# A four-layer decoder trunk on eight cores: column-half sums, alternating banks, reordered first loads, fewer waits

### What is the reference?

```python
def rmsnorm(x, g):
    return x * lax.rsqrt(jnp.mean(x * x, axis=-1, keepdims=True) + EPS) * g

for layer in range(4):
    h = rmsnorm(x, g_norm[layer])
    a_u, a_v, a_gate, q, k, v, b_gate, gate_logits = jnp.split(h @ w_in[layer], splits, axis=-1)
    y_a = chunked_spatial_gating(gelu(a_u), gelu(a_v), w_s[layer], b_s[layer], g_v[layer]) * silu(a_gate)
    y_b = dilated_attention(q, k, v) * silu(b_gate)      # patterns (128,1), (512,4), (2048,16)
    g_a, g_b = jnp.split(sigmoid(gate_logits), 2, axis=-1)
    merged = g_a * (y_a @ w_proj_a[layer]) + g_b * (y_b @ w_proj_b[layer])
    x = x + merged @ w_out[layer]
return rmsnorm(x, g_final)
```

### Which lines change?

The sums put the two halves of a block's 512 columns into partitions 0 to 63 and 64 to 127 of the bank, each by matmuls of 64 output rows and 256 columns; Exp spreads the result over 128 partitions again. In `a2_u`, `a2_g` and `a2_m` every set of four blocks takes the other four banks. The weights lie in DRAM chunk by chunk, 8 KB in a row for each partition; their loads begin after the first half of x block 0 has landed, and ScalarE's queue issues the loads of the later blocks of x. The first rows of v run over four banks, channel tile by channel tile, and come ahead of the second block's sums. A wrapper drops every wait on a semaphore value that the same engine has already waited for.

```diff
+        self.LNV = [self.at(vy + 24576 + i * 1024, [256], F32) for i in range(2)]
...
+def weight_order():
+
     chunks = []
     for l in range(NL):
-        w_in = lambda base, j: d["w_in"][l, :, base + j * WCOLS: base + (j + 1) * WCOLS]
-        sq = lambda name, j: d[name][l, :, j * WCOLS:(j + 1) * WCOLS]
+        w_in = lambda base, j: ("w_in", l, base + j * WCOLS)
...
-        chunks += [sq("w_o", j) for j in range(4)] * 2
+        chunks += [sq("w_o", j) for j in range(4)]
+    return chunks
...
+def weight_chunks(d):
+
+    place = {key: i for i, key in enumerate(weight_order())}
+    chunks = []
+    for l in range(NL):
+        mine = [key for key in weight_order() if key[1] == l]
+        for key in mine + mine[-4:]:
+            chunks.append(d["w"][place[key]])
...
+class Queue:
+
+
+    def __init__(self, eng):
+        self.eng = eng
+        self.passed = {}
+
+    def wait_ge(self, semaphore, value):
+        if self.passed.get(semaphore.name, 0) < value:
+            self.passed[semaphore.name] = value
+            self.eng.wait_ge(semaphore, value)
...
 def tensor_program(eng, m, ps, sem, v, n_chunks):
+    eng = Queue(eng)
...
-            i = mm(ps[bank][:, :], m.ONES, m.SQ[s % 2][ct], ct == 0, ct == 7)
+            for h in range(2):
+                i = mm(ps[bank][64 * h:64 * h + 64, 0:256], m.ONES[:, 0:64], m.SQ[s % 2][ct][:, 256 * h:256 * h + 256],
+                       ct == 0, ct == 7)
...
+    def first_rows(n0, s, c0, banks):
+
+        if n0 == 0:
+            v_weights[0:2] = [acquire(), acquire()]
+        for r in range(4):
+            begin(("v", 0, c0, 4 * s + r), banks[r])
+        for ct in range(8):
+            eng.wait_ge(sem["ht"], s * 8 + ct + 1)
+            for r in range(4):
+                i = 4 * s + r
+                for j in range(2):
+                    ins = mm(ps[banks[r]][:, j * 256:(j + 1) * 256], m.HT[:, ct, i * 128:(i + 1) * 128],
+                             v_weights[2 * c0 + j][:, ct, :], ct == 0 and j == 0, ct == 7)
+                if ct == 7:
+                    end(("v", 0, c0, i), ins)
+
     eng.wait_ge(sem["ones"], 1)
     stats(0, 0, 2)
+    first_rows(0, 0, 0, (4, 5, 6, 7))
+    v_rows(0, 4, 8, (0, 1, 4, 5))
     stats(0, 1, 3)
-    v_rows(0, 0, 8)
+    first_rows(8, 1, 0, (6, 7, 0, 1))
     stats(0, 2, 2)
-    v_rows(0, 8, 13)
+    v_rows(0, 12, 15)
     stats(0, 3, 3)
-    v_rows(0, 13, 32)
+    v_rows(0, 15, 32)
...
         def a2_u(g):
             w = a2_weight("u", g)
+            bs = next_banks()
             for s in range(4):
-                project(("u", l, g, s), s, w, (g % 2) * 128, s)
+                project(("u", l, g, s), bs + s, w, (g % 2) * 128, s)
             if g % 2:
...
+        bankset[0] = 0
...
-        bankset[0] = 4
...
-        act(rs, rs, AF.Ln).then_inc(sem["lnv"], 1)
+        ln = m.LNV[s % 2]
+        act(ln, ln, AF.Ln).then_inc(sem["lnv"], 1)
         eng.wait_ge(sem["lnv"], n + 1)
-        act(rs, rs, AF.Exp, -0.5).then_inc(sem["rstd"], 1)
+        for h in range(2):
+            for r in range(2):
+                ins = act(rs[64 * r:64 * r + 64, 256 * h:256 * h + 256], ln[64 * h:64 * h + 64, :], AF.Exp, -0.5)
+        ins.then_inc(sem["rstd"], 1)
...
+    def load_x(s):
+        for c0 in (0, 4):
+            eng.dma_start(out=m.XT[:, c0:c0 + 4, s * 512:(s + 1) * 512],
+                          in_=d["x"][c0 * 128:(c0 + 4) * 128, s * 512:(s + 1) * 512].rearrange("(c p) t -> p c t", p=128)
+                          ).then_inc(sem["xs"][2 * s + c0 // 4], 16)
+
     def block_squares(l, s):
         for ct in range(8):
             squares(l, s, ct)
 
     block_squares(0, 0)
     rstd(0, 0)
+    load_x(1)
+    v_rows(0, 0, 2)
+    load_x(2)
+    v_rows(0, 2, 6)
     block_squares(0, 1)
+    load_x(3)
+    v_rows(0, 6, 8)
     rstd(0, 1)
-    v_rows(0, 0, 4)
     block_squares(0, 2)
-    v_rows(0, 4, 8)
+    v_rows(0, 8, 12)
     rstd(0, 2)
-    v_rows(0, 8, 10)
     block_squares(0, 3)
-    v_rows(0, 10, 14)
+    v_rows(0, 12, 14)
     rstd(0, 3)
     v_rows(0, 14, 32)
...
+        if l * 4 + s >= 2:
+            eng.wait_ge(sem["rstd"], l * 4 + s - 1)
+        eng.tensor_scalar(out=m.LNV[s % 2], in0=ps[bank][:, 0:256], scalar1=1.0 / D, scalar2=EPS,
                           op0=ALU.mult, op1=ALU.add).then_inc(sem["evac"][bank], 1)
...
     variance(0, 0)
     norm(0, 0)
+    v_rows(0, 0, 8)
     variance(0, 1)
-    norm(0, 1, 0, 4)
-    v_rows(0, 0, 2)
-    norm(0, 1, 4, 8)
-    v_rows(0, 2, 8)
+    norm(0, 1)
+    v_rows(0, 8, 12)
     variance(0, 2)
-    v_rows(0, 8, 10)
     norm(0, 2, 0, 4)
-    v_rows(0, 10, 12)
+    v_rows(0, 12, 14)
     norm(0, 2, 4, 8)
-    v_rows(0, 12, 14)
     variance(0, 3)
...
+    eng.wait_ge(sem["xs"][0], 16)
     for i, w in enumerate(chunks):
         if i >= NSLOT:
             eng.wait_ge(sem["pe"], v.freed[i - NSLOT])
-        eng.dma_start(out=m.W[i % NSLOT], in_=w.rearrange("(kt p) f -> p kt f", p=128)).then_inc(sem["w"][i % NSLOT], 16)
+        eng.dma_start(out=m.W[i % NSLOT], in_=w.rearrange("p (kt f) -> p kt f", kt=8)).then_inc(sem["w"][i % NSLOT], 16)
         if i == NSLOT - 1:
+            eng.wait_ge(sem["xs"][7], 16)
...
-    for s in range(4):
-
-        if s == 1:
-            eng.wait_ge(sem["w"][0], 16)
-            eng.wait_ge(sem["w"][1], 16)
-        if s == 2:
-            eng.wait_ge(sem["w"][2], 16)
-            eng.wait_ge(sem["w"][3], 16)
-        for c0 in (0, 4):
-            eng.dma_start(out=m.XT[:, c0:c0 + 4, s * 512:(s + 1) * 512],
-                          in_=blocks(d["x"], c0, c0 + 4, s)).then_inc(sem["xs"][2 * s + c0 // 4], 16)
+    for c0 in (0, 4):
+        eng.dma_start(out=m.XT[:, c0:c0 + 4, 0:512], in_=blocks(d["x"], c0, c0 + 4, 0)).then_inc(sem["xs"][c0 // 4], 16)
...
+    for i, (name, l, c) in enumerate(weight_order()):
+        w[i] = source[name][l, :, c:c + WCOLS].reshape(8, 128, WCOLS).transpose(1, 0, 2)
+    w = w.reshape(len(weight_order()), 128, 8 * WCOLS)
```

More of the change, by code:

```diff
@@ L170, in far_queries @@
     return queries.rearrange("p (e x m) -> p x e m", e=queries.shape[1] // 256, x=8)[:, x, :, :]
-def weight_chunks(d):
+def weight_order():
     chunks = []
     for l in range(NL):
-        w_in = lambda base, j: d["w_in"][l, :, base + j * WCOLS: base + (j + 1) * WCOLS]
-        sq = lambda name, j: d[name][l, :, j * WCOLS:(j + 1) * WCOLS]
+        w_in = lambda base, j: ("w_in", l, base + j * WCOLS)
+        sq = lambda name, j: (name, l, j * WCOLS)
         chunks += [w_in(5120, j) for j in range(4)]
@@ L207, in __init__, with matmul, activation, tensor_tensor @@
         self.freed = []
+class Queue:
[6 more added lines that the diff above has]
+            self.eng.wait_ge(semaphore, value)
+    def matmul(self, out, **operands):
+        return self.eng.matmul(out, **operands)
+    def activation(self, **operands):
+        return self.eng.activation(**operands)
+    def tensor_tensor(self, **operands):
+        return self.eng.tensor_tensor(**operands)
+    def tensor_scalar(self, **operands):
+        return self.eng.tensor_scalar(**operands)
+    def scalar_tensor_tensor(self, **operands):
+        return self.eng.scalar_tensor_tensor(**operands)
+    def tensor_copy(self, **operands):
+        return self.eng.tensor_copy(**operands)
+    def memset(self, out, value):
+        return self.eng.memset(out, value)
+    def dma_start(self, **operands):
+        return self.eng.dma_start(**operands)
 def tensor_program(eng, m, ps, sem, v, n_chunks):
+    eng = Queue(eng)
     state = dict(chunk=0)
@@ L261, in tensor_program, with v_rows @@
     v_weights = []
-    def v_rows(l, n0, n1):
+    def v_rows(l, n0, n1, banks=None):
         for n in range(n0, n1):
@@ L270, in v_rows @@
                 eng.wait_ge(sem["ht"], (l * 4 + i // 4 + 1) * 8)
-            bank = 4 + n % 4
+            bank = 4 + (n + (2 if l else 0)) % 4
+            if banks:
+                bank = banks[n - n0]
             begin(("v", l, half, i), bank)
@@ L567, in a2_g @@
             w = a2_weight("g", g)
+            bs = next_banks()
             for s in range(4):
-                project(("g", l, g, s), 4 + s, w, (g % 2) * 128, s)
+                project(("g", l, g, s), bs + s, w, (g % 2) * 128, s)
             if g % 2:
@@ L576, in a2_m @@
                 eng.wait_ge(sem["wsm"], l + 1)
+            bs = next_banks()
             for s in range(4):
-                begin(("m", l, g, s), s)
+                begin(("m", l, g, s), bs + s)
                 for c4 in range(4):
-                    ins = mm(ps[s][:, c4 * 128:(c4 + 1) * 128], m.VN[:, g, s * 4 + c4, :], m.WSM[:, g, :], True, True)
+                    ins = mm(ps[bs + s][:, c4 * 128:(c4 + 1) * 128], m.VN[:, g, s * 4 + c4, :], m.WSM[:, g, :], True, True)
                 end(("m", l, g, s), ins)
+        bankset[0] = 0
         a2_u(0)
@@ L591, in tensor_program @@
                 a2_g(g + 1)
-        bankset[0] = 4
         def ya_ready():
             for s in range(4):
```

(22 more changed lines are left out.)

### What did one profiled run look like?

The page is one execution under the profiler, slowest core; times in us unless marked ns, Lnnn a source line. Parts: engine busy times, 40 slices in busy tenths (PEclk is TensorE's granted clock), DMA queues, the critical chain, the costliest instruction groups (busy, mean ns, idle before and its releaser), DMA issues.

```text
span 3172.1 us, 61965 instructions; the slowest of 8 cores (3164.9 to 3172.1 us)
## 1 busy us (share of the span) xinstructions
PE 3087.6 (97%) x21223; PEld 1741.8 (55%) x21536; DVE 1704.3 (54%) x2717; ACT 1458.5 (46%) x2253; POOL 183.2 (6%) x214
## 2 busy tenths in 40 slices
PE   5999999999999999999999999999999999999998
PEld 4656447444665545644475654664447665475443
DVE  4588324643568722564358872257344885236635
ACT  3488416322268832531227872353132886154213
POOL 0000000000000000000000000000010000000000
PEclk9999999999999999999999999999999999999999
DMA  7645233324564533322455542233346554233235
GB/s 183 130 105 103 47 40 41 41 31 57 99 134 97 94 54 41 41 34 34 60 116 116 110 95 33 34 41 41 40 61 141 102 107 80 34 41 41 28 40 146
DMA packets 432441, 230.94 MB, mean 73 GB/s; under 512 B 192656, under 2 KB 422416, under 8 KB 432144
## 3 DMA queue, kind: packets, MB, share of 16 engines
q0 software_dynamic: 216608, 109.39, 26.9%
q1 hardware_dynamic: 215536, 117.56, 14.1%
HBM read 302.73 MB, written 33.55 MB: 106 GB/s over the span
## 4 chain that ended last, share of the span: by engine, by line
PE 94%; DVE 2%; DMA 2%; issue 2%; ACT 1%; DVEq 0%; POOL 0%; ACTq 0%; SPq 0%; POOLq 0%
PE ps L229 94%; DVE arena L912 1%; DMA arena<-w_in 1%; ACT arena L650 1%; DMA arena<-x 1%; DVE arena L886 0%; POOL arena L1208 0%; DVEq L1338 0%; DVE arena L895 0%; DVEq L903 0%; ACTq L654 0%; ACTq L842 0%; SPq L1227 0%; DVEq L906 0%; DVEq L890 0%
## 5 line engine op out<-in xcount | busy, mean ns | idle before, releaser
L229 PE MATMUL ps<-arena 128*128 128x512 bf16 (+5 forms) x21223 | 3087.6, 309 | 72.2 <-ACT arena L650 40.1
L229 PEld LDWEIGHTS ps<-arena 128*128 128x128 bf16 (+1 forms) x21536 | 1741.8, 99 | 1417.7 <-issue 153.4
L650 ACT ACTIVATE arena<-ps 128x512 bf16<-128x512 f32 (+4 forms) x1536 | 1082.0, 724 | 1424.0 <-PE ps L229 1369.7
L886 DVE TENSOR_TENSOR arena<-ps,arena 128x512 bf16<-128x512 f32 (+2 forms) x768 | 518.8, 689 | 762.0 <-PE ps L229 712.7
L886 DVE TENSOR_TENSOR arena<-arena 128x1024 bf16<-128x1024 bf16 (+5 forms) x936 | 567.1, 625 | 292.1 <-ACT arena L650 269.7
L650 ACT ACTIVATE arena<-arena 128x512 bf16<-128x512 f32 (+2 forms) x432 | 264.3, 634 | 173.6 <-DVE arena L886 127.5
L1208 POOL DMA_DIRECT2D arena<-w_in x144 | 126.1, 878 | 1919.0 <-PE ps L229 1918.1
L886 DVE TENSOR_TENSOR ps<-ps,arena 128x512 f32<-128x512 f32 x128 | 79.8, 692 | 129.5 <-PE ps L229 129.5
L962 DVE CAST arena<-ps 128x512 bf16<-128x512 f32 x128 | 88.6, 692 | 59.0 <-PE ps L229 58.2
L912 DVE SCALAR_TENSOR_TENSOR arena<-arena 128x512 bf16<-128x512 f32 (+1 forms) x160 | 108.0, 746 | 5.3 <-ACT arena L650 5.3
L930 DVE CAST arena<-ps 128x512 bf16<-128x512 f32 x64 | 43.9, 687 | 113.7 <-PE ps L229 113.7
(11 more groups left out here) (11 smaller groups left out, 34.0 us busy)
## 6 DMA issues: line engine op xcount, KB each, us to landing
arena<-w_in POOLq DMA_DIRECT2D x144, 512.0 KB, 7.4
arena<-vd SPq DMA_DIRECT2D x224, 192.0 KB, 4.5
vd<-arena SPq DMA_DIRECT2D x128, 192.0 KB, 2.0
arena<-w_o POOLq DMA_DIRECT2D x32, 512.0 KB, 5.8
arena<-vd SPq DMA_DIRECT2D x128, 96.0 KB, 4.6
arena<-vd SPq DMA_DIRECT2D x32, 384.0 KB, 6.3
arena<-x SPq DMA_DIRECT2D x8, 1024.0 KB, 12.6
arena<-w_pb POOLq DMA_DIRECT2D x16, 512.0 KB, 5.7
```

What stands on the lines that cost most here:

```text
L229: return eng.matmul(out, lhsT=lhsT, rhs=rhs, start=start, stop=stop, skip_group_check=True)
L650: return eng.activation(out=out, in_=in_, func=func, scale=scale)
L886: return eng.tensor_tensor(out=out, in0=a, in1=b, op=op)
```

### What were the times without the change?

| | before |
|---|---|
| median of 3 runs | 3269.04 us (3173.11 to 3330.02) |
| profiled execution | 3173.72 us |
| its span, slowest core | 3172.1 us (cores 3164.9 to 3172.1), clock 0.998 on every core |
| TensorE busy | 3087.6 us, 97% |
| VectorE, ScalarE busy | 1704.3 us, 1458.5 us |
| chain that ended last | TensorE 94%, VectorE 2%, DMA 2%, issue 2% |
| weight chunk, 512 KB written | 7.4 us from issue to landing |
| TensorE busy in 0 to 20, 20 to 40 us | 4.28 us, 3.53 us |
| TensorE busy in 40 to 60, 60 to 80 us | 19.95 us, 19.95 us |
| TensorE busy in the last 32 us | 18.39 us |

### What happened to the run time?

New time over old: 0.9841, so faster.

| | before | changed |
|---|---|---|
| median | 3221.1 us of 4 (3173.11 to 3330.02) | 3123.12 us of 4 (3122.01 to 3307.35) |
| undisturbed executions | 3173.11, 3173.16 | 3122.01, 3123.04, 3123.2 |
| profiled execution, span | 3173.72, 3172.1 us | 3122.01, 3120.2 us |

The ratio is 0.9841, 95% interval 0.9813 to 0.987.

A forecast was written before the change was run, and what follows sets the result against it. The prediction took TensorE, busy for 97% of the span, to bound the kernel. Its terms 22 + 14 + 4 + 3 = 43 us came off 3173, giving 3130 us, range 3105 to 3160.

The forecast's parts named there:

- 22 us for the start: Start of the first layer, up to where q and k begin: an earlier v gives back about 22 us.
- 14 for the sums: Sums of squares: column halves may run side by side on TensorE, saving an estimated 14 us.
- 4 for the banks: a2 stage: alternating banks remove most of TensorE's waits there, counted as 4 us.
- 3 for the dropped waits: Waits already satisfied: dropping them bears on gaps like the 5.3 us put down to issue, counted as 3 us.
- begin near 18 us: First layer's start: the rows of v were to begin near 18 us, instead of about 40.5 us.
- the wait for weights at the first q and k: Work after the rows of v: before the change it began at 105.36 us, after a 4.02 us wait for weights.
- The pause ahead of the second block's rows: First layer's start: a new gap before the second block's rows, allowed for with 4 us.
- the saving of 0.8 us a set: Sums of squares: 0.8 us saved in each set that TensorE bounds, where a set takes 1.8 us.
- 17 were counted: Sums of squares: 17 of the 20 sets were taken to be bound by TensorE.
- a half-width Ln and variance pay for four Exps: ScalarE and VectorE, in the tail: the half-width Ln and variance make up for the four Exps; no separate size.

### Why the total came out near, and which steps of it were wrong

The forecast was 3130 us (3105 to 3160), 43 us off the 3173 us of the kernel before; measured were 3123 us, 50 us off. The time is inside the range and the change within 2%, as forecast. But of its four terms, 22 us for the start, 14 for the sums, 4 for the banks and 3 for the dropped waits, none has its size right. The first two were too large by 15 us, the last two too small by 22, and a fifth of 3 us was missed. That the total is near is luck.

**The main cause of the gain was the step with the smallest term.** A wrapper drops every wait for a semaphore value that the same engine has already waited for. The forecast gave this 3 us, sized by the 5.3 us of TensorE's idle time at its 512-column matmuls that the trace of before puts down to "issue". With every wait issued again, and nothing else changed, the four attention stages took 18.9 us longer and the kernel 3139.84 us: these waits are 19 of the 50 us, the largest part.

What failed is the row by which the term was sized. That row stands only where matmul records are missing from the trace: six of the eight cores before have all their records and nothing of it, and the changed kernel, whose waits are dropped, has 5.7 us of it on the two cores that lack 309 records. The real cost was elsewhere. A wait that is already satisfied has no releaser to be listed under; it is an instruction of its own in the queue (59432 instructions against 62687 with them all). The cost shows at the short score matmuls of 128 columns, which come in groups of 8: 117.6 us of busy time against 109.1, and 5.5 us of idle time against none, 14.0 of the 18.9 us in one row. Windows over the first layer's attention show how little of it is idle time (window, length, TensorE busy, clock, DMA share, GB/s). Before, on core 0, which has all its records:

```profile
160.00:240.00 80.00, 79.56 (x856) 1.00 0.47 98
240.00:320.00 80.00, 79.45 (x820) 1.00 0.55 101
```

0.99 us are missing in 160 us, which over four attention stages of some 220 us each would be about 5 us, an estimate that fits the 5.5. (Core 4 lacks 3.07 us in the same windows, most of it missing records.) In the changed kernel both windows are full, 80.00 us.

With the waits put back on TensorE alone 14.0 of the 18.9 us came back, so most is TensorE's own queue. Why the other engines' waits make the remaining 4.9 us stays open. In the Trainium skill, "Perfetto Trace Analysis", Identifying Dependency Chains, it is said that an instruction waiting on several engines may have further semaphore instructions inserted ahead of it. The counts agree that waits stand in the queue as instructions: 3255 more with all of them, 1908 of these on TensorE.

**The start was overrated: 22 us forecast, 11.7 measured.** The forecast had the rows of v, the first projections, begin near 18 us in place of 40.5, ahead of the second block's sums, and that was right in kind. With the whole start undone, the kernel took 3132.84 us, 10 to 11 us more. The 11.7 us are those of the slowest cores; over all eight cores the first scores came 10.0 us earlier on average, from 5.8 to 15.6 us. Much of this spread was there before: the wait for weights at the first q and k, which the forecast took from the slowest core at 4.02 us, is 2.55 to 2.62 us on three other cores and absent on four. The sizes were off in three places.
- The rows of v began at 20.84 us, not at 18: the weights were issued at 9.61 us, when the first half of the first block of x had landed, and TensorE waited 5.45 us for them, with the rest of that block under way beside them.
- From there to q and k the forecast's numbers leave 65 us, the trace has about 74 (20.84 to about 95). The pause ahead of the second block's rows, allowed for with 4 us, was 5.24 us on the slowest core and 3.9 us on the seven others: that term was about right. Not counted were a second pause of 1.65 us and the fourth block's sums, which followed ScalarE's squares and stretched over 2.1 us, where a set elsewhere takes 0.8.
- Not counted either was the slow clock. The first 128 weight loads of v took 16.39 us and the 64 behind the pause 9.41 us, where 64 later ones took 6.89: about 2.5 us each time. In the first of these stretches only the pace is that of the lower clock, and the granted clock reads 1.00; why is open. The windows of the changed kernel behind the pause have the granted clock at 0.50, the lower of its two levels (1.2 GHz), after TensorE had been idle for 5.24 us:

```profile
40.00:42.00 2.00, 0.00 (x0) 0.00 (x0) 0.01 (x1) 0.95 (x3) 0.00 (x0) 1.00 0.96 327
42.00:44.00 2.00, 0.00 (x0) 0.00 (x0) 0.18 (x1) 1.94 (x5) 0.00 (x0) 0.77 1.04 330
44.00:46.00 2.00, 1.29 (x7) 0.93 (x8) 2.00 (x4) 1.86 (x4) 0.00 (x0) 0.50 0.96 292
46.00:48.00 2.00, 2.00 (x11) 1.40 (x10) 2.00 (x4) 1.82 (x4) 0.00 (x0) 0.50 1.01 323
```

**The sums were overrated: 14 us forecast, 8.9 shown.** The sums of squares over channels put the two halves of a block's columns into different column groups of TensorE. That these run side by side was right, and the saving of 0.8 us a set nearly so: with the whole-block sums back, each layer start took 2.96 us more, 0.74 us for each of four sets. Wrong was the number of sets that bound: 17 were counted, 12 paid. Those at the end gave nothing: from the last weight load to the end both kernels took 48 us, and with the whole-block sums back it was 48 us too. Those of the first layer's start seem to cost about 2 us. Part of that is a step that the forecast had the wrong way round, that a half-width Ln and variance pay for four Exps: the pause that waits for this chain is 3.90 us with them and 3.31 us with whole blocks.

**The alternating banks were underrated: 4 us forecast, 9.9 shown.** In branch A's a2 stages every set of four blocks now takes the other four banks. The mechanism was right: with the fixed banks back, where `u` and `m` share four banks, TensorE waited on ScalarE 37 times in place of 9, and each a2 stage took 2.4 to 2.7 us more. The forecast had taken half of some 8 us of listed waits. The row of these matmuls gave back 6.3 us of idle time and 4.4 us of busy time, 187.4 us against 183.0, so the list of waits held only a part of the cost.

**A fifth term was missed.** The layers' starts gained 11.9 us and the sums explain 8.9. The rest, 3.0 us, fits the rows of v, which from layer 1 on begin in banks 6 and 7 and no longer in banks 4 and 5 that the output projection has just filled: before had three waits on VectorE there, 2.5 us in all, and the changed kernel has none. This was read from the traces and not tried by itself; other causes are not excluded.

The parts shown by undoing them, 18.9 + 0.4 for the waits, 9.9 for the banks, 8.9 for the sums, with 11.7 for the start and 3.0 for the rows of v as the traces have them, make 52.8 us of a span that fell by 51.9.

### What carries over to other kernels?

Before you read idle time, compare the number of matmul records with that of weight loads: here 313 missing records passed for 5.3 us of "issue" and made a TensorE that was 98% busy look 97% busy, and cores of the same execution with all their records stood beside it. When the bounding engine is that busy, don't size its small losses by the list of waits alone. Look at the busy time of its shortest instructions too, and put the waits back in a run of its own; satisfied waits in front of short matmuls cost about 5 us in each attention stage here. Count which instances of a step are bound by the engine that gets cheaper, since 5 of 17 sets of sums gave nothing or seemed to cost time. Two kernels whose weight loads come in the same order can be compared stage by stage at those loads, to some tenths of a microsecond; do it on several cores, as the start gained 5.8 us on one and 15.6 us on another.

### What did the runs show of the hardware?

- 1908 satisfied waits more on TensorE cost 14.5 us, 7.6 ns each on average, but nearly all of it in the attention stages; the stretches of projections between them moved by less than 0.1 us.
- Matmuls of 64 output rows into partitions 0 to 63 and 64 to 127 with all 128 input rows ran side by side: at the starts of layers 1 to 3 a set of sums cost 0.74 us less than the whole-block form, of 1.8 us.
- The first matmuls of v, from 20.84 us, ran at the pace of the lower clock (12 matmuls of 256 columns in 2 us, 20 a few us later), although the granted clock in those windows reads 1.00:

```profile
22.00:24.00 2.00, 2.00 (x12) 1.34 (x10) 2.00 (x4) 0.00 (x0) 0.00 (x0) 1.00 0.98 188
...
26.00:28.00 2.00, 2.00 (x20) 1.80 (x19) 0.00 (x0) 0.00 (x0) 0.00 (x0) 1.00 1.03 308
```

  Why these windows differ was not settled. Norm, which feeds them a channel tile of eight matmuls each 0.67 us, began at 18.39 us and was ahead of them.
- With each weight chunk in runs of 8 KB the queue of the weights moved 30240 packets in place of 216608, but the median time from issue to landing hardly changed: 8.6 us before and 8.7 us now for the loads between 120 and 340 us, 5.5 and 5.2 us for those between 560 and 680 us. GpSimd's time to issue one fell from 0.88 to 0.53 us.
